# Six places instead of four for the cached values, the next inputs split one item later, and two fetches moved ahead of the last key store

## The chip, the cores and the metric

The kernel runs on the 8 cores of one Trainium2 chip as one launch. The time is the device time of the slowest core in microseconds (us): 763.24 us, median of 3 runs (762.84 to 765.26). The engines are PE (TensorE matmuls, PEld its weight loads), DVE (VectorE), ACT (ScalarE), POOL (GpSimd) and SP (SyncE, whose queue issues most transfers).

## The reference, cut to what matters

One step of a hybrid decoder layer over a prompt of 2048 positions and over 8 samples of 8 positions, each sample with 8192 cached positions:

```python
p = x @ w_in                                  # columns: q | k | v | forget gates | pool channels
logf = log_sigmoid(f_logit + b_f)
qc = cumsum(logf);  kc = concat(kc_past, qc)  # per head
s = q.k * HEAD_DIM**-0.5 + qc[t] - kc[s]      # causal
att = softmax(s) @ v                          # keys and values: paged cache, then this step's
pool, new_pool = multi_pool(u, ...)           # windows 2, 4, 8, 16
x1 = layer_norm(ALPHA * x + concat(att, pool) @ w_out)
ff, new_conv = conv_ffn(x1, ...)
x2 = layer_norm(ALPHA * x1 + ff)
```

Outputs are x2, k, v, logf, new_pool and new_conv, for the prompt and for the samples. Products are made in three matmuls on two-part operands: each float32 operand is split into a rounded part (`_hi`, made by a copy on ACT) and the remainder (`_lo`, a subtraction on DVE), and hi·hi, lo·hi and hi·lo are summed (lines L146 to L148).

## The kernel before, in words

There are three stages. Stage A (`stage_project`, names with `A_`) projects q, k, v and gates, attends over the cached positions of this core's sample, and runs to about 347 us. Stage B (`stage_attention`, `B_`) is the causal attention of the prompt, by heads. Stage C (`C_`) is the feed-forward part. The change lies in stage A and in the hand-over from A to B.

**Items.** After this core's own q and pool channels, stage A goes through 60 items, k = 0 to 59, written as (gi, j): eight groups `gi` of inputs, each with eight items (six in the last two). An item with j < 4 is half a tile of values and gates (24 matmuls into `A_ps_b`), one with j of 4 or more is a block of keys (24 matmuls into `A_ps_a`), about 3.0 us either way. Groups 0 to 5 go in order; the last two groups are mixed: (6,1), (6,3), (6,4), (6,5), (7,1), (7,3), (6,6), (6,7), (7,4) to (7,7). All engines walk the same list, each with its share of every item in program order, so an instruction that waits holds up all that stands behind it on its engine.

**The next group's inputs.** `load_x` (SP, L352, 1024 KB into `A_x_raw`) is issued at j = 7, behind that item's key store `store_k` (L403). Its split is in two halves: `x_round` (ACT, L634) and `x_rest` (DVE, L809), placed in the list by `X_AT`: behind the items j = 3 and j = 5 of groups 0 to 5 (the first half with j = 3, the second with j = 5), and j = 3 and 4 of group 6. PE waits for the second half (`x_lo_done`, L595) ahead of the first item of each group.

**Cached keys and values.** 32 loads of keys and then 32 of values, 512 KB each, are issued by POOL as indirect DMAs (L1173) into a ring of four places (`cache`, `RING`). Value load u is good for two tiles (`tau`) of the past. It goes through `values_high` (ACT, L726, a copy into one of three buffers `cv_hi`), `values_rest` (DVE, L973, a subtraction in its place of the ring) and `times_v` (PE, L541 and L542, four matmuls). The 64 tiles are spread over the items k = 31 to 57. Load u waits until the tiles of load u-4 are used (`pv_done`):

```python
pool.wait_ge(s["pv_done"], 2 * (old - TAUS // 2) + 2)
```

**The softmax of the past.** In between, for k = 24 to 28, DVE subtracts the maxima (L1004), ACT takes the exponentials (L739), and the probabilities are split (ACT L734, DVE L978).

**The hand-over.** At k = 58 SP writes the gates' rows to memory (L430, four DMAs into `sc_aug`); at k = 59 it stores the last block of keys of pair 1 (L403). Stage B then begins on SP: the second half of the first head's keys (`load_first_keys(1)`, L1253 and L1254), a wait until the gates' rows are stored, the rows of head 0 and of the queries (`load_rows` L1274, `B_qb` L1297), and the keys of head 1 (`load_k`, L1264, L1267), which wait for all stores. PE's first logits (L1357) wait until three gate loads have landed (`q_aug`, 48); for head 1 POOL must first have copied its keys (L1626).

## Time and profile before

| | before |
|---|---|
| median of 3 runs | 763.24 us (762.84 to 765.26) |
| the profiled execution | 758.21 us |
| its span, slowest core (core 2) | 756.1 us |
| spans of the 8 cores | 745.0 to 756.1 us |
| PE busy, core 2 | 690.6 us (91%) |
| DVE, ACT, POOL busy | 491.3, 378.6, 291.6 us |
| DMA over the span | 140.50 MB, 185 GB/s |

The profile is of one execution, on its slowest core; a window `A:B` is in us from the span's start. The profiled execution took 758.21 us, 2.1 us more than its span. In a row of a window there follow its length, the busy time (and count) of PE, PEld, DVE, ACT and POOL, "PEclk", the DMA engines' mean busy share and GB/s. "PEclk" is the granted clock of TensorE as a share of 2.4 GHz, so that a stretch at half is at the level of 1.2 GHz.

### The profile page before, as it was taken

The numbers are of one execution on the slowest core, as the hardware profiler recorded it, in microseconds if no ns is written. First come the engines' busy times: TensorE is split into PE (matmuls) and PEld (weight loads), VectorE is DVE, ScalarE is ACT, GpSimd is POOL, SyncE is SP. The second block draws the span as 40 slices with busy tenths as digits, with TensorE's granted clock in tenths as the row PEclk, the third lists the DMA queues.
The fourth block names the chain that finished last, engine by engine and source line by source line (L and its number), as shares of the span: only waits on it lengthen the run. The fifth ranks groups of instructions, "written<-read, shape, count | busy, mean of one in ns | idle before, by whom it ended". The sixth has DMA issues, their size and how long they took to land. (4 is left out here: it accounts for less than half of the span.)

```text
span 756.1 us, 14168 instructions; the slowest of 8 cores (745.0 to 756.1 us)
## 1 busy us (share of the span) xinstructions
PE 690.6 (91%) x5341; PEld 666.7 (88%) x5341; DVE 491.3 (65%) x864; ACT 378.6 (50%) x728; POOL 291.6 (39%) x408
## 2 busy tenths in 40 slices
PE   3999999999998997998979999969599999999992
PEld 3989999999987996988879999868499999999991
DVE  3656757577657764654736665658879999856515
ACT  4346535443445354412435556745378878755312
POOL 0127222221022332201446666605759776540033
PEclk9999999999999999999989999979799999999997
DMA  8989796775467877828778877052355655336401
GB/s 238 262 212 215 222 266 194 225 210 169 150 181 257 284 216 246 234 74 208 246 213 223 242 188 251 29 178 57 142 164 198 194 171 180 129 123 230 151 2 58
DMA packets 74871, 140.50 MB, mean 186 GB/s; under 512 B 8940, under 2 KB 50444, under 8 KB 74804
## 3 DMA queue, kind: packets, MB, share of 16 engines
q1 hardware_dynamic: 65508, 105.78, 46.4%
q0 software_dynamic: 9296, 33.82, 15.3%
q8 instruction: 43, 0.70, 0.4%
q14 instruction: 24, 0.20, 0.1%
HBM read 115.60 MB, written 23.96 MB: 185 GB/s over the span
## 5 line engine op out<-in xcount | busy, mean ns | idle before, releaser
L146 PE MATMUL C_ps_all<-C_x_hi,C_u_hi 128*128 128x266 f32 x352 | 101.4, 288 | 8.9 <-POOL C_x_lo L2136 8.9
L148 PE MATMUL C_ps_all<-C_x_hi,C_u_lo 128*128 128x266 f32 x352 | 101.2, 288 | 0.0
L147 PE MATMUL C_ps_all<-C_x_lo,C_u_hi 128*128 128x266 f32 x352 | 101.0, 287 | 0.0
L1357 PE MATMUL B_ps_l<-B_qa,B_ka 128*128 128x258 f32 (+2 forms) x256 | 72.2, 305 | 8.9 <-DMA B_kb<-sc_aug 4.9
L1173 POOL DMA_INDIRECT A_cache<-cache_v,A_idx x32 | 34.3, 1072 | 116.4 <-PE A_ps_o L542 103.9
L146 PE MATMUL A_ps_a<-A_x_hi,A_wk_hi 128*128 128x256 f32 (+1 forms) x256 | 76.0, 297 | 1.0 <-DVE A_kst L858 1.0
L146 PEld LDWEIGHTS C_ps_all<-C_x_hi,C_u_hi 128*128 128x128 f32 x352 | 67.2, 191 | 9.3 <-issue 9.3
L148 PE MATMUL A_ps_a<-A_x_hi,A_wk_lo 128*128 128x256 f32 (+1 forms) x256 | 74.1, 290 | 0.0
L147 PE MATMUL A_ps_a<-A_x_lo,A_wk_hi 128*128 128x256 f32 (+1 forms) x256 | 74.1, 289 | 0.0
L1611 POOL TENSOR_TENSOR B_p_lo<-B_p,B_p_hi 128x516 fp32r<-128x516 f32 x45 | 58.3, 1297 | 40.2 <-ACT B_p_hi L1462 40.1
L146 PE MATMUL A_ps_b<-A_wv_hi,A_x_hi 128*128 128x264 f32 (+1 forms) x240 | 69.8, 291 | 2.4 <-DVE A_wv_lo L825 1.8
L1173 POOL DMA_INDIRECT A_cache<-cache_k,A_idx x32 | 32.0, 999 | 100.0 <-PE A_ps_t L491 68.6
L1358 PE MATMUL B_ps_l<-B_qb,B_kb 68*128 68x258 f32 (+5 forms) x256 | 68.1, 288 | 0.0
L147 PE MATMUL A_ps_b<-A_wv_lo,A_x_hi 128*128 128x264 f32 (+1 forms) x240 | 67.9, 283 | 0.0
L148 PE MATMUL A_ps_b<-A_wv_hi,A_x_lo 128*128 128x264 f32 (+1 forms) x240 | 67.8, 283 | 0.0
L147 PEld LDWEIGHTS C_ps_all<-C_x_lo,C_u_hi 128*128 128x128 f32 x352 | 67.3, 191 | 0.0
L148 PEld LDWEIGHTS C_ps_all<-C_x_hi,C_u_lo 128*128 128x128 f32 x352 | 67.1, 191 | 0.0
L2006 DVE TENSOR_TENSOR C_u_lo<-C_u_raw,C_u_hi 128x1024 fp32r<-128x1024 f32 x44 | 59.4, 1349 | 10.7 <-ACT C_u_hi L1867 10.7
L1357 PEld LDWEIGHTS B_ps_l<-B_qa,B_ka 128*128 128x128 f32 x256 | 50.3, 197 | 10.7 <-DMA B_kb<-sc_aug 5.5
L941 DVE TENSOR_TENSOR A_kt_lo<-A_ps_t,A_kt_hi 128x512 fp32r<-128x512 f32 x64 | 41.2, 685 | 26.5 <-ACT A_kt_hi L702 26.4
L1450 ACT ACTIVATE B_p<-B_ps_l 128x516 f32<-128x516 f32 x56 | 33.7, 603 | 41.1 <-PE B_ps_l L1358 36.6
L973 DVE TENSOR_TENSOR A_cv_lo<-A_cache,A_cv_hi 128x1024 fp32r<-128x1024 f32 x32 | 38.9, 1223 | 21.5 <-ACT A_cv_hi L726 20.7
(301 smaller groups left out, 2292.2 us busy)
## 6 DMA issues: line engine op xcount, KB each, us to landing
C_u_raw<-w_up_t SPq DMA_DIRECT2D x44, 512.0 KB, 4.4
C_wd_raw<-w_down_t SPq DMA_DIRECT2D x16, 704.0 KB, 4.2
sc_v<-A_vst SPq DMA_DIRECT2D x12, 768.0 KB
sc_k<-A_kst SPq DMA_DIRECT2D x16, 512.0 KB, 4.2
A_x_raw<-x_prev SPq DMA_DIRECT2D x7, 1024.0 KB
B_ka<-sc_k SPq DMA_DIRECT2D x26, 256.0 KB
B_va<-sc_v SPq DMA_DIRECT2D x8, 768.0 KB, 6.7
B_vl<-sc_v SPq DMA_DIRECT2D x8, 768.0 KB, 9.5
```

The costliest lines, as they stand in the source:

```text
L146: nc.tensor.matmul(out, a_hi, b_hi, start=first, stop=False)
L147: nc.tensor.matmul(out, a_hi, b_lo, start=False, stop=False)
L148: return nc.tensor.matmul(out, a_lo, b_hi, start=False, stop=last)
L941: nc.vector.tensor_tensor(kt_lo[:, tau % 2, :], ps_t[:, tau % 2, :], kt_hi[:, tau % 2, :].bitcast(F32), ALU.subtract)\
L973: nc.vector.tensor_tensor(cv_lo[:, b, :], cache[:, b, :], cv_hi[u % VR][:, :].bitcast(F32), ALU.subtract)\
L1173: pool.indirect_dma_start(cache[:, load % RING, :], None, src, bass.IndirectOffsetOnAxis(ap=idx[:, u:u + 1], axis=0))\
L1357: nc.tensor.matmul(out, ka[b][:, keys], qa[:, h, cols], start=True, stop=False, skip_group_check=True)
L1358: last = nc.tensor.matmul(out, kb[b][rows, keys], qb[rows, h, cols], start=False, stop=not masked, skip_group_check=True)
L1450: last = nc.scalar.activation(p_all[:, i % RA, :, :], ps_l[:, n % BANKS, :, 0:QC], ACT.Exp, scale=SCALE)
L1611: last = nc.gpsimd.tensor_tensor(p_lo[:, i % RP, :, :], p_all[:, i % RA, :, :], p_hi[:, i % RP, :, :].bitcast(F32), ALU.subtract)
L2006: nc.vector.tensor_tensor(u_lo[:, n % UR, :, :], u_raw[:, n % UR, :, :], u_hi[:, n % UR, :, :].bitcast(F32), ALU.subtract)\
```

## The change

It has three parts.

1. **Six places.** Value loads go round six places, `V_PLACE = (4, 0, 1, 2, 3, 5)`: the four of the ring, place 4 over the pool inputs `ut` (free once `own_stored` and `pooled_done` are reached) and place 5 over `kt_hi` (free after the last batch of keys, `qk_done`). Load u waits for the tiles of load u-6. Buffers that lay there move: `o_rows`, the gates' temporaries `gmag` to `gtot` and `cs` to the softmax's rows `st`, `ch` beside `cbias`.
2. **Later split.** The halves of the next inputs are placed by `((4, 6), (4, 5))`: behind j = 4 and 6 in groups 0 to 5, and at (6,4) and (6,5) in group 6, where the second half (`X_EARLY`) goes ahead of the item's own split of keys.
3. **Hand-over.** At k = 59 SP issues the second half of the first head's keys, waits for the gates' rows, and issues their three loads, all ahead of the last key store.

```diff
-    X_AT = ((3, 5), (3, 4))
+    X_AT = ((4, 6), (4, 5))
+    X_EARLY = (GROUPS - 2, 5)
...
+    V_PLACE = (4, 0, 1, 2, 3, 5)
+    V_RING = len(V_PLACE)
...
+    def value_in(u):
+
+        return 16 * ((TAUS // 2 // RING if value_place(u) < RING else 0) + u // V_RING + 1)
...
+        raw = [cache[:, r, :] for r in range(RING)] + [m.alias(f"cv_raw{i}", [P, 2 * AW], F32, a)[:, :] for i, a in enumerate((ut_at, slot5_at))]
+        low = [cv_lo[:, r, :] for r in range(RING)] + [m.alias(f"cv_low{i}", [P, 2 * AW], F32R, a)[:, :] for i, a in enumerate((ut_at, slot5_at))]
...
             for k, (gi, j) in enumerate(ITEMS):
+                if k == len(ITEMS) - 1:
+                    keep["load_first_keys"](1)
+                    keep["load_gates"]()
...
             def values_high(u):
-                load = TAUS // 2 + u
-                act.wait_ge(cache_in[load % RING], 16 * (load // RING + 1))
+                act.wait_ge(cache_in[value_place(u)], value_in(u))
...
+                if (gi, j) == X_EARLY:
+                    x_round(gi + 1, 1)
...
-                if j in X_AT[gi == GROUPS - 2] and gi + 1 < GROUPS:
+                if j in X_AT[gi == GROUPS - 2] and gi + 1 < GROUPS and (gi, j) != X_EARLY:
...
-                if load >= RING:
-                    old = load - RING
-                    if old < TAUS // 2:
-                        pool.wait_ge(s["t_done"], 2 * old + 2)
+                if load < TAUS // 2:
+                    src, u, place = io["cache_k"], load, load % RING
+                    if load >= RING:
+                        pool.wait_ge(s["t_done"], 2 * (load - RING) + 2)
+                else:
+                    src, u = io["cache_v"], load - TAUS // 2
+                    place = value_place(u)
+                    if u >= V_RING:
+                        pool.wait_ge(s["pv_done"], 2 * (u - V_RING) + 2)
+                    elif place < RING:
+                        pool.wait_ge(s["t_done"], 2 * (TAUS // 2 - RING + place) + 2)
+                    elif u == 0:
+                        pool.wait_ge(s["own_stored"], 48)
+                        pool.wait_ge(s["pooled_done"], G)
                     else:
-                        pool.wait_ge(s["pv_done"], 2 * (old - TAUS // 2) + 2)
+                        pool.wait_ge(s["qk_done"], BATCHES)
...
+        def load_gates():
+
+            nc.sync.wait_ge(keep["stores"]["aug_stored"], dict(keep["stage_a_stores"])["aug_stored"])
+            load_rows(0, 0)
+            nc.sync.dma_start(qb[HD:AUG, :, :].bitcast(F32), sc["aug"][:, 0:4, SEQ - QC:].rearrange("h k t -> k h t")).then_inc(s["q_aug"], 16)
+            load_rows(0, 1)
...
-            load_first_keys(1)
-            sp.wait_ge(keep["stores"]["aug_stored"], stores["aug_stored"])
-            load_rows(0, 0)
-            sp.dma_start(qb[HD:AUG, :, :].bitcast(F32), sc["aug"][:, 0:4, SEQ - QC:].rearrange("h k t -> k h t")).then_inc(s["q_aug"], 16)
-            load_rows(0, 1)
```

The order of the DVE's instructions across the items (3,3) to (3,6), before (A_x_lo is the remainder of the next inputs, A_cv_lo of cached values, A_kst of keys, A_st the scores of the past, A_pr the probabilities):

```order
L973 TENSOR_TENSOR A_cv_lo<-A_cache,A_cv_hi_108 128x1024 [waits A_cv_hi_done]
L809 TENSOR_TENSOR A_x_lo<-A_x_raw,A_x_hi 128x4x256 [waits A_x_hi_done]
L858 TENSOR_TENSOR A_kst<-A_ps_a,A_kst 128x256 [waits A_k_hi_done]
L998 COPY A_mb<-A_ps_s 128x64 [waits A_spread]
L1000 TENSOR_TENSOR A_pn<-A_sn,A_mb 8x64 [waits A_spread_out]
L1004 TENSOR_TENSOR A_st<-A_st,A_mb 128x512 x2
L973 TENSOR_TENSOR A_cv_lo<-A_cache,A_cv_hi_109 128x1024 [waits A_cv_hi_done]
L858 TENSOR_TENSOR A_kst<-A_ps_a,A_kst 128x256 [waits A_k_hi_done]
L1004 TENSOR_TENSOR A_st<-A_st,A_mb 128x512 x2
L978 TENSOR_TENSOR A_pr<-A_st,A_pr 128x8x64 [waits A_p_hi_done] x2
L809 TENSOR_TENSOR A_x_lo<-A_x_raw,A_x_hi 128x4x256 [waits A_x_hi_done]
L858 TENSOR_TENSOR A_kst<-A_ps_a,A_kst 128x256 [waits A_k_hi_done]
```

The same place on DVE after the change:

```order
L993 TENSOR_TENSOR A_cv_lo<-A_cache,A_cv_hi_110 128x1024 [waits A_cv_hi_done]
L829 TENSOR_TENSOR A_x_lo<-A_x_raw,A_x_hi 128x4x256 [waits A_x_hi_done]
L878 TENSOR_TENSOR A_kst<-A_ps_a,A_kst 128x256 [waits A_k_hi_done]
L1024 TENSOR_TENSOR A_st<-A_st,A_mb 128x512 x2
L998 TENSOR_TENSOR A_pr<-A_st,A_pr 128x8x64 [waits A_p_hi_done] x2
L878 TENSOR_TENSOR A_kst<-A_ps_a,A_kst 128x256 [waits A_k_hi_done]
L1024 TENSOR_TENSOR A_st<-A_st,A_mb 128x512 x2
L829 TENSOR_TENSOR A_x_lo<-A_x_raw,A_x_hi 128x4x256 [waits A_x_hi_done]
```

The second half of the inputs, for which PE waits at the start of group 4, now stands behind one more block of keys and two more subtractions of scores.

ACT's order around the items (6,3) to (6,5), before (A_x_hi is the rounded part of group 7's inputs, A_cv_hi that of cached values):

```order
L634 CAST A_x_hi<-A_x_raw 128x4x256 [waits A_a_done,A_x_in1]
L726 CAST A_cv_hi_109<-A_cache 128x1024 [waits A_pv_done,A_cache_in3]
L694 CAST A_kst<-A_ps_a 128x256 [waits K_k_stored0,A_a_done]
L634 CAST A_x_hi<-A_x_raw 128x4x256 [waits A_a_done,A_x_in1]
L726 CAST A_cv_hi_107<-A_cache 128x1024 [waits A_pv_done,A_cache_in0]
L694 CAST A_kst<-A_ps_a 128x256 [waits A_a_done]
```

The same place on ACT after the change:

```order
L744 CAST A_cv_hi_110<-A_cv_raw_127 128x1024 [waits A_pv_done,A_cache_in5]
L713 CAST A_kst<-A_ps_a 128x256 [waits K_k_stored0,A_a_done]
L653 CAST A_x_hi<-A_x_raw 128x4x256 [waits A_a_done,A_x_in1]
L744 CAST A_cv_hi_108<-A_cv_raw_126 128x1024 [waits A_pv_done,A_cache_in4]
L653 CAST A_x_hi<-A_x_raw 128x4x256 [waits A_a_done,A_x_in1]
L713 CAST A_kst<-A_ps_a 128x256 [waits A_a_done]
```

The copy of one value load, and a block of keys, come out from behind the first half of the inputs; the second half stays ahead of the last block of keys of (6,5).

SP's order at the hand-over, before (sc_aug holds the gates' rows, sc_k the keys, B_ka and B_kb are stage B's key buffers):

```order
L430 DMA sc_aug<-A_ch 16x8x128 x3
L403 DMA sc_k<-A_kst 128x4x256 [waits A_a_out]
L1253 DMA B_ka_166<-sc_k 64x1024 [waits K_k_stored0]
L1254 DMA B_kb_167<-sc_k 64x1024
L1274 DMA B_kb_167<-sc_aug 6x1024 [waits K_aug_stored]
L1297 DMA B_qb<-sc_aug 4x8x258
L1274 DMA B_kb_167<-sc_aug 6x1024
L1264 DMA B_ka_162<-sc_k 64x1024 [waits K_v_stored1,K_own_stored,K_v_stored0,K_stored,K_k_stored1,A_a_done]
```

The same place on SP after the change:

```order
L449 DMA sc_aug<-A_ch 16x8x128 x3
L1296 DMA B_ka_170<-sc_k 64x1024 [waits K_k_stored0]
L1297 DMA B_kb_171<-sc_k 64x1024
L1280 DMA B_kb_171<-sc_aug 6x1024 [waits K_aug_stored]
L1286 DMA B_qb<-sc_aug 4x8x258
L1280 DMA B_kb_171<-sc_aug 6x1024
L419 DMA sc_k<-A_kst 128x4x256 [waits A_a_out]
L1307 DMA B_ka_166<-sc_k 64x1024 [waits K_v_stored1,K_own_stored,K_v_stored0,K_stored,K_k_stored1,A_a_done]
```

Five loads and the wait for the gates' rows have moved ahead of the last key store, and the keys of head 1 still follow it.

## Rows read from the trace of the kernel before

**Rows 1.** The page: busy time of each engine; then spans and clocks of two cores.

```profile
PE 690.6 (91%) x5341; PEld 666.7 (88%) x5341; DVE 491.3 (65%) x864; ACT 378.6 (50%) x728; POOL 291.6 (39%) x408
...
core 1: 754.6 us, clock 0.969
core 2: 756.1 us, clock 0.966
```

**Rows 2.** PE's waits, core 2, 0 to 400 us: total us, times, longest.

```profile
PE A_ps_o L541 <- DVE A_cv_lo L973: 7.1, 5, 3.2
...
PE A_ps_b L146 <- DVE A_x_lo L809: 0.5, 1, 0.5
```

**Rows 3.** Timeline of PE, core 2: start, duration, [idle before <- releaser].

```profile
212.49 0.39 PE L146 MATMUL A_ps_b<-A_wv_hi,A_x_hi 128*128 128x256 f32 x1 [0.52 <-DVE A_x_lo L809]
...
230.43 0.50 PE L541 MATMUL A_ps_o<-A_cv_hi,A_pr 128*128 128x512 f32 x1 [2.42 <-DVE A_cv_lo L973]
...
290.90 0.50 PE L541 MATMUL A_ps_o<-A_cv_hi,A_pr 128*128 128x512 f32 x1 [0.98 <-DVE A_cv_lo L973]
...
298.11 0.50 PE L541 MATMUL A_ps_o<-A_cv_hi,A_pr 128*128 128x512 f32 x1 [3.15 <-DVE A_cv_lo L973]
...
303.99 0.29 PE L146 MATMUL A_ps_b<-A_wv_hi,A_x_hi 128*128 128x264 f32 x1
...
349.93 0.36 PE L1357 MATMUL B_ps_l<-B_qa,B_ka 128*128 128x258 f32 x1 [3.32 <-issue]
```

**Rows 4.** Timelines of POOL and ACT, core 2: value loads, copies.

```profile
216.79 0.94 POOL L1173 DMA_INDIRECT A_cache<-cache_v,A_idx  x1 [3.54 <-PE A_ps_o L542]
220.66 0.94 POOL L1173 DMA_INDIRECT A_cache<-cache_v,A_idx  x1 [2.93 <-PE A_ps_o L542]
...
228.07 1.04 ACT L726 CAST A_cv_hi<-A_cache 128x1024 fp32r<-128x1024 f32 x1 [3.92 <-DMA A_cache<-cache_v,A_idx]
...
294.81 1.04 ACT L634 CAST A_x_hi<-A_x_raw 128x1024 fp32r<-128x1024 f32 x1 [4.82 <-DMA A_x_raw<-x_prev]
```

**Rows 5.** Windows, core 2: us, busy of PE, PEld, DVE, ACT, POOL, then clock.

```profile
231.10:235.50 4.40, 4.40 (x26) 4.39 (x25) 4.40 (x4) 1.05 (x1) 0.00 (x0) 0.64 0.91 309
236.80:239.80 3.00, 3.00 (x26) 3.00 (x25) 1.23 (x1) 0.10 (x1) 1.87 (x2) 1.00 0.56 176
...
298.70:303.20 4.50, 4.50 (x26) 4.50 (x25) 3.10 (x4) 0.27 (x1) 0.00 (x0) 0.62 0.01 5
...
349.90:354.90 5.00, 4.97 (x29) 5.00 (x30) 2.28 (x4) 0.00 (x0) 1.24 (x2) 0.66 1.02 255
210.00:330.00 120.00, 111.09 (x760) 101.81 (x759) 76.22 (x114) 51.28 (x96) 31.23 (x29) 0.97 0.73 225
```

**Rows 6.** Timeline of DVE, core 2, at group 4's start and at (6,4).

```profile
211.22 1.22 DVE L809 TENSOR_TENSOR A_x_lo<-A_x_raw,A_x_hi 128x1024 fp32r<-128x1024 f32 x1
212.35 0.42 DVE L858 TENSOR_TENSOR A_kst<-A_ps_a,A_kst 128x256 fp32r<-128x256 f32 x1
212.68 1.28 DVE L1004 TENSOR_TENSOR A_st<-A_st,A_mb 128x512 f32<-128x512 f32 x2
...
296.83 1.23 DVE L973 TENSOR_TENSOR A_cv_lo<-A_cache,A_cv_hi 128x1024 fp32r<-128x1024 f32 x1 [5.59 <-ACT A_cv_hi L726]
```

**Rows 7.** Hand-over, core 2: timelines of SP, POOL, PE; key stores' us to landing.

```profile
335.53 2.49 SPq L430 DMA_DIRECT2D sc_aug<-A_ch  x4
341.84 0.36 SPq L403 DMA_DIRECT2D sc_k<-A_kst  x1
...
343.80 0.48 SPq L1274 DMA_DIRECT2D B_kb<-sc_aug  x1
...
352.49 1.04 POOL L1626 CAST B_ka<-B_ka 64x1024 fp32r<-64x1024 f32 x1 [3.61 <-DMA B_kb<-sc_aug]
358.93 0.28 PE L1357 MATMUL B_ps_l<-B_qa,B_ka 128*128 128x258 f32 x1
...
sc_k<-A_kst SPq DMA_DIRECT2D x5, 512.0 KB, 3.5
```

More of the change, by code:

```diff
@@ L268, in stage_project @@
                                enumerate((("mx", P), ("dg", 64), ("mb", P), ("sm", P), ("rec", P)), 2))
+        ch = m.alias("ch", [P, 4, P], F32R, m.at)
         cbias = m.sb("cbias", [P, TAUS, H])
@@ L315, in stage_project @@
         own_in = [m.sem(f"own_in{i}") for i in range(XQ)]
-        cache_in = [m.sem(f"cache_in{r}") for r in range(RING)]
+        cache_in = [m.sem(f"cache_in{r}") for r in range(V_RING)]
         FIRST_K = MAXW
@@ L533, in times_v @@
             def times_v(tau):
-                load, ch = TAUS // 2 + tau // 2, tau // CHUNK
+                place, ch = value_place(tau // 2), tau // CHUNK
                 pe.wait_ge(s["cv_lo_done"], tau // 2 + 1)
@@ L541, in times_v @@
                 nc.tensor.matmul(ps_o[:, :], probs, cv_hi[tau // 2 % VR][:, values], start=tau == 0, stop=False, skip_group_check=True)
-                last = nc.tensor.matmul(ps_o[:, :], probs, cv_lo[:, load % RING, values], start=False, stop=False, skip_group_check=True)
+                last = nc.tensor.matmul(ps_o[:, :], probs, low[place][:, values], start=False, stop=False, skip_group_check=True)
                 last.then_inc(s["pv_done"], 1)
@@ L725, in values_high @@
                     act.wait_ge(s["pv_done"], 2 * (u - VR) + 2)
-                nc.scalar.copy(cv_hi[u % VR][:, :], cache[:, load % RING, :]).then_inc(s["cv_hi_done"], 1)
+                nc.scalar.copy(cv_hi[u % VR][:, :], raw[value_place(u)]).then_inc(s["cv_hi_done"], 1)
             def probs_high(c):
@@ L970, in values_rest @@
             def values_rest(u):
-                b = (TAUS // 2 + u) % RING
+                place = value_place(u)
                 dve.wait_ge(s["cv_hi_done"], u + 1)
-                nc.vector.tensor_tensor(cv_lo[:, b, :], cache[:, b, :], cv_hi[u % VR][:, :].bitcast(F32), ALU.subtract)\
+                nc.vector.tensor_tensor(low[place], raw[place], cv_hi[u % VR][:, :].bitcast(F32), ALU.subtract)\
                     .then_inc(s["cv_lo_done"], 1)
@@ L1091, in vector @@
                     key_batch(b)
+                if (gi, j) == X_EARLY:
+                    x_rest(gi + 1, 1)
                 if j < 4:
@@ L1126, in vector @@
                         values_rest(u)
-                if j in X_AT[gi == GROUPS - 2] and gi + 1 < GROUPS:
+                if j in X_AT[gi == GROUPS - 2] and gi + 1 < GROUPS and (gi, j) != X_EARLY:
                     x_rest(gi + 1, X_AT[gi == GROUPS - 2].index(j))
@@ L1164, in gpsimd @@
                         .then_inc(s["wk_lo_done"], 1)
-                if load >= RING:
-                    old = load - RING
-                    if old < TAUS // 2:
-                        pool.wait_ge(s["t_done"], 2 * old + 2)
-                    else:
-                        pool.wait_ge(s["pv_done"], 2 * (old - TAUS // 2) + 2)
-                src, u = (io["cache_k"], load) if load < TAUS // 2 else (io["cache_v"], load - TAUS // 2)
-                pool.indirect_dma_start(cache[:, load % RING, :], None, src, bass.IndirectOffsetOnAxis(ap=idx[:, u:u + 1], axis=0))\
-                    .then_inc(cache_in[load % RING], 16)
+                if load < TAUS // 2:
[4 more added lines that the diff above has]
+                    src, u = io["cache_v"], load - TAUS // 2
+                    place = value_place(u)
+                    if u >= V_RING:
[5 more added lines that the diff above has]
+                        pool.wait_ge(s["pooled_done"], G)
+                    else:
+                        pool.wait_ge(s["qk_done"], BATCHES)
+                pool.indirect_dma_start(raw[place], None, src, bass.IndirectOffsetOnAxis(ap=idx[:, u:u + 1], axis=0))\
+                    .then_inc(cache_in[place], 16)
         return Stage(sync, tensor, scalar, vector, gpsimd)
@@ L1244, in tail_bank, with load_rows @@
             return (ps_o if i % 2 else ps_m)[:, 0:256].rearrange("p (b a d) -> p b a d", b=2, a=2)[:, :, a, :]
+        def load_rows(h, half):
+            b, keys = h % KB, slice(half * HALF, (half + 1) * HALF)
+            nc.sync.dma_start(kb[b][HD:BOTH, keys].bitcast(F32), sc["aug"][h, 4:10, keys]).then_inc(k_in[b][half] if h else s["q_aug"], 16)
+        def load_gates():
[3 more added lines that the diff above has]
+            load_rows(0, 1)
         def load_first_keys(half):
@@ L1269, in load_k @@
                     load_rows(h, half)
-            def load_rows(h, half):
-                b, keys = h % KB, slice(half * HALF, (half + 1) * HALF)
-                sp.dma_start(kb[b][HD:BOTH, keys].bitcast(F32), sc["aug"][h, 4:10, keys]).then_inc(k_in[b][half] if h else s["q_aug"], 16)
             def load_v(pair, half):
```

13 lines of the change are left out of this document (8 added, 5 removed).

## The prediction

> **What bounds the kernel now.** The page comes first: PE is busy for 690.6 of 756.1 us on core 2 and beside its weight loads (88%) no engine is above 65% [rows 1]. So the time is PE's matmuls plus what PE waits, plus what matmuls lose where the clock is at its lower level; an edit that adds no matmul can only move the last two. Core 2 is the slowest core, core 1 is 1.5 us shorter [rows 1].
>
> PE's waits up to 400 us are read next, as the change lies there. Five waits for the remainder of cached values come to 7.1 us, and only one of the hand-overs between groups waits for the remainder of the inputs, 0.5 us [rows 2]. The timeline of PE places them: 2.42 us at 230.43, 0.98 at 290.90 and 3.15 at 298.11 before value matmuls, and 3.32 at 349.93 before the first logits of stage B [rows 3]. The other two value waits are 7.1 - 6.55 = 0.55 together and are left as they are.
>
> The windows tell what a wait costs besides itself. Behind the wait of 2.42 us, 26 matmuls of an item take 4.40 us at a mean clock of 0.64; the same 26 take 3.00 at 1.00 [rows 5]. Part of that stretch was at the lower level, 1.2 GHz, and PE had idled ahead of it. Behind the wait of 3.15 us the item takes 4.50 at 0.62, and the first 5.00 us of logits run at 0.66 [rows 5]. So each of the three long waits is followed by a loss of about 1.4 to 1.5 us. Behind the short ones at 212.49 and 290.90 there is none: over 210 to 330 us the mean clock is 0.97, which is 120 x 0.03 = 3.6 us in all, and the two stretches hold 4.40 x 0.36 + 4.50 x 0.38 = 3.3 of it [rows 5].
>
> Then who was late. At 230.43 it is a transfer: the copy at 228.07 was released by its value load, issued at 216.79, so 11.3 us from issue to use [rows 4]. At 298.11 it is not: the subtraction at 296.83 waited 5.59 us for ACT [rows 6], whose copy stood behind the copy of the next inputs, which at 294.81 had waited 4.82 us for their transfer [rows 4]. ACT works in program order, so a late input held up a value that was there.
>
> **Part 1, six places.** Nothing is added on an engine: the same 32 loads, copies and subtractions. Loads are a tile pair apart, 220.66 - 216.79 = 3.9 us [rows 4], so each, freed two loads earlier, is issued 7.7 us earlier. Lateness to cure is 2.42 and 0.98 us; both go, with the 1.40 of clock behind the first (4.40 - 3.00): **-4.80** (bounds -4.80 and 0, if loads issued earlier only land slower: the DMA share is 0.73 over 210 to 330 us but 0.91 at 309 GB/s in 231 to 235 [rows 5]). I take the lower end, as 7.7 us is three times the largest lateness. The two loads that now come before the softmax of the past lie beside it; if they delayed a key load they would cost up to their own 3.9 us each, which is within the upper bound taken for the range. The moved gate buffers and the moved rows add no instruction: 0.
>
> Here a rule speaks against this part. The row shows 11.3 us from issue to use. The Trainium skill (DMA: Bandwidth & Descriptors, Anatomy of one DMA — SWDGE (gpsimd) path) gives about 2.0 us and bytes over 436e3 per us, which makes an estimate of 3.2 us for a load of 512 KB. By it four places were enough, the late values had another cause, and the sum would lack the -4.80; the trace does not agree at this place, and the measurement decides.
>
> **Part 2, the later split, in group 6.** The value copy leaves its place behind the inputs' copy, so the 3.15 us at 298.11 and the 4.50 - 3.00 = 1.50 of clock go: **-4.65**. What is late next is the input itself. PE starts group 7 at 303.99 now [rows 3]; without 0.98, 3.15 and 1.50 it asks at 298.4. The inputs land at about 294.8 as before [rows 4], since their issue follows the same key store. After that come a copy of 1.04, a value copy of 1.04 and the second half's copy of 1.04 [rows 4], then the subtraction of 1.22 [rows 6]: 294.8 + 3.1 + 1.2 = 299.1, or 299.4 where DVE fits a value's subtraction in between. The new wait is **+1.0** (bounds 0.3, if the value copy has been done before, and 3.15, if the old wait only moves).
>
> **Part 2, the other groups.** In group 4 the second half was done at 211.22 + 1.22 = 212.44 and PE waited 0.52 for it. Now one block of keys and two subtractions of scores come first; they take from 212.35 to 212.68 + 1.28 = 213.96 [rows 6], so **+1.6** (bounds 0, if DVE catches up, and 1.7). The wait becomes 2.1 us. Of a clock loss behind it, 1.40 was seen after 2.42 and none after 0.98; I take half, **+0.7** (0 to 1.4). In the other five hand-overs PE waits for no input now; DVE idles 120 - 76 = 44 us over some 32 items [rows 5], 1.4 us an item, more than the 1.22 of the moved subtraction; as that is a mean over full and empty items, I take **+0.2** for all five together (bounds 0, and 1.2 in each of groups 5 and 6, the other two among the value loads).
>
> **Part 3, hand-over.** Five DMAs move ahead of the key store on SP's queue, with a wait for the gates' rows that now holds the store. The rows' stores are issued by 338.02; they have landed by 343.80, where the first load now starts behind store and keys [rows 7]. Between them I take the key store's 3.5 us to landing [rows 7] from the last of the four issues, 335.53 + 0.75 x 2.49 + 3.5 = 340.9. The loads start 2.9 us earlier and so does the first logit, 0.4 us after PE has finished its last matmul of stage A at 349.93 - 3.32 = 346.61: 3.32 becomes 0.4, and the 5.00 x (1 - 0.66) = 1.7 of clock, which I set at 1.5 by the two items above, goes: **-4.4** (bounds 0 for 343.8, and -4.8 for 338.0). What the store pays: three loads of about 0.4 us from 340.9 end at 342.0, against its start at 341.84 [rows 7], so 0.2 later. Behind it come head 1's keys and POOL's copy, which ends at 352.49 + 1.04 = 353.5, while PE asks at 358.93 - 4.4 = 354.5 [rows 7]: still covered, by 0.8 us. If that is gone, the excess comes back as a wait.
>
> **The sum.** -4.80 - 4.65 + 1.0 + 1.6 + 0.7 + 0.2 - 4.4 = **-10.35 us**. The profiled execution took 758.21, so about 747.9 in such an execution; that one is 5.0 below the median of 763.24. Made against the median: **752.9 us**. Other cores have waits of the same kinds, so I let core 2 stay the slowest.
>
> **The rivals.**
> - *Values stay late.* Loads are bound by what the DMA engines move, and an earlier issue lands no earlier, or the transfer was not the cause. (By the rule of the Trainium skill cited above it would be the latter.) For it: share 0.91 and 309 GB/s where the first value is late. Against: 0.56 and 176 GB/s one item later, 0.73 in the mean [rows 5]. Without -4.80: 757.7 us.
> - *The hand-over's wait is replaced,* by late gate rows or by the keys of head 1, whose cover is only 0.8 us. Against: the store is held 0.2 us at most if rows land at 340.9. Without -4.4: 757.3 us.
> - *Slower: every hand-over waits for the split.* The place is the first item of each of seven groups, where copy and subtraction of the second half, 1.04 + 1.22, stand in PE's way, with about 1.45 of clock behind: 7 x 3.7 = 26 us. Against the gains of 4.80 + 4.65 + 4.4 = 13.85 that makes 763.24 + 12 = 775 us. It decides at 13.85 / 7 = 2.0 us a group. For it: group 4 has nothing in hand already. Against: five of the groups wait for no input now, and DVE is 64% busy there [rows 5].
> - *No change:* the waits taken away were covered by others, as DVE or the core that ends last; 763 us. The trace speaks against it, since PE's idle time ends at named releasers that the edits move.
>
> **How the numbers follow.** Forecast 0.72 (its own bounds, with parts 1 and 3 at the values taken: 749.3 to 758.1), values late 0.10, hand-over replaced 0.07, no change 0.05, slower by the splits 0.06. The range of 746.5 to 760 holds the forecast with its bounds, the first two rivals, and some 2 us for a gain that other cores or a full clock may add; outside are the last two and some of the first. A measurement of this kernel tells about 0.3%, 2.3 us, from no change: faster than 760.9 gets 0.88, within 0.06, slower 0.06.
>
> **What would show it.** In the new profile: no wait for the remainder of values above 0.5 us in 225 to 295; the wait before the value matmuls of (6,4) gone and one of about 1 us before group 7's first item; about 2 us before group 4's, for the remainder of the inputs; the first logits within 1 us of the last matmul of stage A; of the three stretches at a clock of 0.62 to 0.66 none left where they were, and one new one at most, behind group 4's start. It is wrong if waits for the inputs' remainder total over 6 us, if the value waits stay, or if head 1's logits wait for POOL.

## The result and the profile after

The changed kernel takes 760.83 us (median of 21 runs, 756.4 to 772.27) against 765.29 us of the kernel before on the same chips (21 runs, 761.34 to 791.34): a ratio of 0.994, 95% interval 0.9917 to 0.9964. That is 4.6 us faster, with the interval from 2.8 to 6.4. The forecast was 10.35 us, so the sign was right and the size was not. The ratios leave out executions in which one die ran at a lower clock, which the medians include. The slowest of eight cores counts, and in the profiled execution their spans lie between 747.6 and 759.1 us; so the ratios tell how much, and the traces tell where.

The profiled execution of after took 761.17 us; its slowest core is now core 1 (759.1 us), and core 2 has 757.1. PE's work is the same: 690.1 us on core 1 against 690.6 on core 2 before [rows 1]. The rows below are of core 2 in both profiles. PE's waits of core 2, 0 to 400 us, in total, times, longest:

```profile
PE A_ps_b L146 <- DVE A_x_lo L829: 4.0, 3, 2.1
PE B_ps_m L1409 <- DVE B_top L1558: 2.0, 1, 2.0
...
PE B_ps_m L146 <- DVE B_vt L1604: 1.8, 1, 1.8
...
PE A_ps_o L560 <- DVE A_cv_low L993: 1.7, 2, 1.2
...
PE B_ps_l L1390 <- DMA B_qb<-B_mrow: 0.8, 1, 0.8
```

The 7.1 us for cached values [rows 2] have become 1.7 (and 0.2 for a wait as before), the 3.3 before stage B's logits are gone, and in their place stand 4.0 us for the inputs' remainder and two waits in stage B that were 0 (`B_vt`) and 0.9 (`B_top`). The timeline of PE places them:

```profile
214.71 0.39 PE L146 MATMUL A_ps_b<-A_wv_hi,A_x_hi 128*128 128x256 f32 x1 [2.06 <-DVE A_x_lo L829]
...
236.04 0.50 PE L560 MATMUL A_ps_o<-A_cv_hi,A_pr 128*128 128x512 f32 x1 [0.50 <-DVE A_cv_low L993]
...
250.29 0.39 PE L146 MATMUL A_ps_b<-A_wv_hi,A_x_hi 128*128 128x256 f32 x1 [0.41 <-DVE A_x_lo L829]
...
299.39 0.50 PE L560 MATMUL A_ps_o<-A_cv_hi,A_pr 128*128 128x512 f32 x1 [1.20 <-DVE A_cv_low L993]
301.67 0.59 PE L146 MATMUL A_ps_b<-A_wv_hi,A_x_hi 128*128 128x264 f32 x1 [1.54 <-DVE A_x_lo L829]
...
345.18 0.36 PE L1390 MATMUL B_ps_l<-B_qa,B_ka 128*128 128x258 f32 x1
...
347.67 0.39 PE L146 MATMUL B_ps_m<-A_wv_hi,A_x_hi 128*128 128x256 f32 x1 [1.77 <-DVE B_vt L1604]
359.17 0.69 PE L1409 MATMUL B_ps_m<-K_ident,B_top 128*128 128x128 f32 x2 [1.97 <-DVE B_top L1558]
368.53 0.39 PE L1390 MATMUL B_ps_l<-B_qa,B_ka 128*128 128x258 f32 x1 [0.79 <-DMA B_qb<-B_mrow]
```

These answer to [rows 3]. 214.71 is group 4's start (0.52 before), 250.29 group 5's, 301.67 group 7's first item (no wait before). The waits of 2.42, 0.98 and 3.15 us are gone. The first logits stand at 345.18 without a wait, 4.75 us earlier than the 349.93 of before. But the matmul that stood at 367.89 in before stands at 368.53 here: 23 us later the whole lead is lost (further on it comes back and goes again, see what stays open, below). Windows (columns as in [rows 5]) show the clock behind the waits:

```profile
214.70:219.40 4.70, 4.69 (x25) 4.67 (x26) 1.48 (x3) 1.26 (x3) 0.00 (x0) 0.64 0.62 138
301.60:307.30 5.70, 5.63 (x25) 5.64 (x26) 1.48 (x3) 0.00 (x0) 0.00 (x0) 0.50 0.45 167
...
347.60:352.60 5.00, 4.93 (x28) 4.93 (x29) 3.09 (x7) 0.00 (x0) 0.00 (x0) 0.66 0.86 170
359.10:369.10 10.00, 9.14 (x62) 7.99 (x63) 6.86 (x16) 0.81 (x3) 2.07 (x2) 0.84 0.87 252
```

An item of 24 matmuls, 3.0 us at 1.00 [rows 5], took 4.70 behind group 4's wait and 5.70, all at 1.2 GHz, behind the two waits ahead of group 7. The 5.00 us behind the wait for `B_vt` run at 0.66, as the 5.00 behind the first logits' wait did in before [rows 5]: that loss has moved and has not gone.

### The profile page after: what moved, and what is told of

Read it like the earlier page. It is cut to its first block and busy times, and to the rows that moved or that the text cites. A ratio compares the mean times of both kernels' runs of the same rounds, so it can differ in the third digit from the quotient of the medians.

```text
span 759.1 us, 14167 instructions; the slowest of 8 cores (747.6 to 759.1 us)
## 1 busy us (share of the span) xinstructions
PE 690.1 (91%) x5341; PEld 665.4 (88%) x5341; DVE 490.2 (65%) x864; ACT 378.2 (50%) x728; POOL 288.2 (38%) x408
## 5 line engine op out<-in xcount | busy, mean ns | idle before, releaser
L146 PE MATMUL A_ps_b<-A_wv_hi,A_x_hi 128*128 128x264 f32 (+1 forms) x240 | 71.4, 298 | 6.0 <-DVE A_x_lo L829 4.0
L1204 POOL DMA_INDIRECT A_cache<-cache_k,A_idx x32 | 30.3, 948 | 101.3 <-PE A_ps_t L510 69.7
L146 PEld LDWEIGHTS A_ps_b<-A_wv_hi,A_x_hi 128*128 128x128 f32 x240 | 46.6, 194 | 8.9 <-DVE A_x_lo L829 5.6
L721 ACT CAST A_kt_hi<-A_ps_t 128x512 fp32r<-128x512 f32 x64 | 34.5, 591 | 39.7 <-PE A_ps_s L523 39.7
```

The costliest lines, as they stand in the source:

```text
L146: nc.tensor.matmul(out, a_hi, b_hi, start=first, stop=False)
L721: nc.scalar.copy(kt_hi[:, tau % 2, :], ps_t[:, tau % 2, :]).then_inc(s["kt_hi_done"], 1)
L1204: pool.indirect_dma_start(raw[place], None, src, bass.IndirectOffsetOnAxis(ap=idx[:, u:u + 1], axis=0))\
```

## The experiments

All kernels are variants of the changed one, timed in 5 rounds against the kernel before on the same chip. In short (median, ratio with its 95% interval):

| variant | median us | ratio |
|---|---|---|
| the change | 760.83 | 0.994 (0.9917 to 0.9964) |
| six places alone | 763.82 | 0.9968 (0.9937 to 0.9998) |
| later split alone | 765.98 | 0.9999 (0.9972 to 1.0026) |
| hand-over alone | 763.14 | 0.9966 (0.9927 to 1.0005) |
| six places and hand-over | 759.58 | 0.9921 (0.9894 to 0.9949) |
| the same, split later in group 6 alone | 757.97 | 0.9924 (0.9896 to 0.9952) |
| that, gates' rows alone ahead of the store | 759.78 | 0.9911 (0.9876 to 0.9947) |
| that, inputs ahead of the key store | 754.69 | 0.9864 (0.9823 to 0.9905) |
| group 6 alone, store first, then rows | 760.03 | 0.992 (0.9878 to 0.9961) |
| inputs first, tail stores earlier | 754.9 | 0.9866 (0.9815 to 0.9917) |
| the same, store first | 755.27 | 0.9877 (0.9817 to 0.9936) |
| inputs first, tail earlier, values copied first | 751.1 | 0.982 (0.9779 to 0.986) |
| the same, head 0's values behind the row | 753.26 | 0.9908 (0.9873 to 0.9942) |

The intervals are 0.25 to 0.5% wide to each side, so neighbours in this table are often not told apart by their times; what is concluded below rests on rows, and where on times it says so.

### One part at a time

**Six places alone.** The split and SP's order are put back:

```diff
-    X_AT = ((4, 6), (4, 5))
-    X_EARLY = (GROUPS - 2, 5)
+    X_AT = ((3, 5), (3, 4))
+    X_EARLY = None
...
-                if k == len(ITEMS) - 1:
-                    keep["load_first_keys"](1)
-                    keep["load_gates"]()
...
+            load_first_keys(1)
+            load_gates()
             sp.wait_ge(keep["last_done"], keep["last_n"])
```

> The six places alone, split and hand-over as before. Theory A (the places give what was worked out, the other two parts give nothing or cost): PE's waits for the remainder of values lose the ones that a transfer ended (2.42 us and 0.98 us on core 2 of before) with 1.4 us of clock; the one behind the late inputs at (6,4), about 3 us, stays; 3 to 5 us less than before. Theory B (the gain of the whole change is that of the hand-over, the places only move loads): no difference, within 1 us of before.

Measured: 0.9968, 2.4 us faster, less than half of the 4.8 that the forecast took for this part. The two transfer-ended waits are gone as expected, but the wait at (6,4), 3.15 at most on core 2 before, is now 5 us or more on six of the eight cores, up to 8.8. On three cores a wait for values of 1.3, 2.0 or 4.2 us stands one group earlier too; on the last of these the values had landed, and their copy stood behind a copy of group 6's inputs that had waited 4.1 us. On core 1, timelines of PE, SP and ACT:

```profile
299.88 0.80 PE L557 MATMUL A_ps_o<-A_cv_hi,A_pr 128*128 128x512 f32 x1 [8.74 <-DVE A_cv_low L990]
...
279.12 1.63 SPq L368 DMA_DIRECT2D A_x_raw<-x_prev  x1
...
296.58 1.05 ACT L650 CAST A_x_hi<-A_x_raw 128x1024 fp32r<-128x1024 f32 x1 [9.60 <-DMA A_x_raw<-x_prev]
297.53 1.04 ACT L741 CAST A_cv_hi<-A_cv_raw 128x1024 fp32r<-128x1024 f32 x1
```

ACT stood idle 9.60 us for the inputs, which took 17.5 us from issue to copy, and the value copy stood behind it; then PE waited 8.74. Over the eight cores, issue to copy is 12.2 us in before and 14.7 here (the mean of the same two rows on each core). In the variants with four places it is 12.2, 12.4 and 12.8, in those with six and the inputs' load in its old place 13.8 to 15.3. So with six places group 7's inputs take 1 to 3 us longer in the mean of the cores, which neither theory had; these are single executions, in which one core differs from another by more (9.9 to 17.5). Why is left open: the value loads are issued at the same distances around the inputs' issue in both.

**The later split alone.** Four places and the old order on SP; only the new `X_AT` and `X_EARLY` stay, with `V_PLACE = (0, 1, 2, 3)`.

> The later split alone, four places and the hand-over as before. Theory A: group 4 starts with a wait of about 2.1 us for the inputs' remainder and a stretch at a lower clock behind it (1.4 us), group 5 with 0.4, group 7 with 1 to 2.5 us and a stretch behind it; against that 3.15 and 1.5 us are gone at (6,4) on those cores that had them: 0 to 4 us slower than before. Theory B (as the prediction had it): group 7's wait is 1.0 us with no stretch behind it, 2 us faster than before.

Measured: 0.9999 (0.9972 to 1.0026), no difference. Core 2's waits, 195 to 400 us:

```profile
PE A_ps_b L146 <- DVE A_x_lo L826: 3.3, 3, 2.1
PE A_ps_o L557 <- DVE A_cv_lo L990: 3.1, 4, 2.0
```

The 3.15 at (6,4) is gone, and 3.3 us for the inputs stand for it, 2.0 to 2.1 of these at group 4's start on every core. Theory A's lower end; with four places the later split pays for itself and no more. Theory B's 2 us are within the interval's end (2.1), but the waits speak against it.

**The hand-over alone.** Four places, the old split, the new order on SP.

> The hand-over alone, four places and the split as before. Theory A: the first logits come 3.3 us earlier behind stage A's last matmul, the last key store lands 5 to 6 us after its issue instead of 3.5, and ACT's copy of the tail values, which waits for that landing, holds PE: new waits for B_vt, B_top and the queries' row sum to 3 us within the first 30 us of stage B; within 1.5 us of before in the end. Theory B: the 3.3 us and the clock behind them are kept: 4 to 5 us faster.

Measured: 0.9966 (0.9927 to 1.0005), so 2.6 us faster, between the two theories, and theory A's bound of 1.5 us missed. The rows are those of A. On core 3 the waits from 335 to 400 us, then SP's rows of the last key store and of the first load that waits for it, then ACT:

```profile
PE B_ps_m L146 <- DVE B_vt L1604: 2.0, 1, 2.0
PE B_ps_l L1390 <- DMA B_qb<-B_mrow: 1.9, 1, 1.9
...
343.82 0.38 SPq L419 DMA_DIRECT2D sc_k<-A_kst  x1
350.09 0.45 SPq L1307 DMA_DIRECT2D B_ka<-sc_k  x1
...
350.10 0.43 ACT L1514 CAST B_vt<-B_ps_m 128x128 fp32r<-128x128 f32 x2 [4.10 <-DMA sc_k<-A_kst]
```

The store takes 6.3 us to land. ACT's copy of the tail values `B_vt` waits for that landing; PE waits for the copy's remainder.

**Six places and the hand-over, without the later split.** Only `X_AT` and `X_EARLY` go back.

> Six places and hand-over, split as before, so the whole change without its second part. Theory A (the later split costs): as fast as the whole change or up to 4 us faster, no wait of 2 us at group 4, but the wait of some 3 us at (6,4) is back on the cores whose inputs land late. Theory B (the later split gains 2 us): 2 us slower than the whole change, some 7 to 9 us faster than before only if the hand-over's gain is kept.

Measured: 0.9921 (0.9894 to 0.9949), against 0.994 for the whole change: theory A's direction, though the intervals overlap. Group 4's wait is 0.5 on all cores, and the wait at (6,4) is 3.8 to 8.6 us. So, by the rows, with six places the later split takes a long wait away in group 6 and costs in groups 4 and 5; by the times the two nearly cancel.

### Where the split is needed

**Later split in group 6 alone**, with six places and the hand-over as in the change:

```diff
-    X_AT = ((4, 6), (4, 5))
+    X_AT = ((3, 5), (4, 5))
```

> Six places and the hand-over as in the change, the later split in group 6 alone; groups 0 to 5 split where they did before. Theory A (the split is needed only where six places delay the inputs, in group 6): group 4 starts with a wait of 0.5 us and no stretch at a lower clock, group 5 with none, the value wait at (6,4), 4 to 9 us with six places and the old split, is under 0.5; group 7 still waits 2 to 3 us for values and inputs. 2 to 4 us faster than the whole change, 7 to 9 faster than before. Theory B (what group 4 loses is made up by a wait later): as the whole change, within 1 us.

Measured: 0.9924 (0.9896 to 0.9952). By its time it is not told apart from the whole change. In the rows, groups 4 and 5 are as expected (0.5 and none on all cores), but ahead of group 7 the waits are up to 4.8 us for values and up to 1.5 for inputs, the longest not on the same core. Core 0, waits from 195 to 330 us and ACT's timeline:

```profile
PE A_ps_o L560 <- DVE A_cv_low L993: 4.1, 2, 3.6
PE A_ps_b L146 <- DVE A_x_lo L829: 2.1, 2, 1.5
...
294.79 1.04 ACT L653 CAST A_x_hi<-A_x_raw 128x1024 fp32r<-128x1024 f32 x1 [4.11 <-DMA A_x_raw<-x_prev]
295.75 1.04 ACT L744 CAST A_cv_hi<-A_cv_raw 128x1024 fp32r<-128x1024 f32 x1
```

Expectation A missed there: on core 0 PE arrives at the value matmuls ahead of group 7 at 294.5 where it came at 297.9 in the whole change. The inputs, though issued 3.7 us earlier, were copied only about 2 us earlier (294.79 against 296.74), and PE waits for them. The split has moved the queue behind the inputs by one item, it has not removed it.

**Inputs ahead of the key store.** As the next variant below (gates' rows alone ahead of the last store), and at j = 7 SP issues `load_x` before `store_k`:

```diff
+                if j == 7 and gi + 2 < GROUPS:
+                    load_x(gi + 2)
                 if j in (5, 7):
                     store_k(gi, (j - 4) // 2)
...
-                if j == 7 and gi + 2 < GROUPS:
-                    load_x(gi + 2)
```

> As the run with the gates' rows alone ahead of the store, and the next inputs' load is issued ahead of the key store of j = 7 in place of behind it. Theory A (group 7 waits because its inputs land some 14 us after their issue, behind a store of 512 KB): inputs land 1 to 2.5 us earlier, group 7's wait and the value wait ahead of it fall from 2.7 to about 0.5 us and the stretch at a lower clock behind goes: 2 to 4 us faster than the run beside it. Theory B (the inputs share the transfer engines with the value loads, so the order on SP's queue changes nothing): no difference, waits as there.

Measured: 0.9864 (0.9823 to 0.9905), 754.69 us against 759.78 beside it on the same chip. The longest wait for values up to 330 us is 0.5 us on four cores and 2.0 to 3.7 on the other four; those for inputs stay at 1.2 to 1.5. So part of A's gain: four cores are cured, four are not.

**Values copied first.** As the variant with the tail's stores earlier (below), and in item (6,4) ACT's value copy goes ahead of the inputs' first half:

```diff
+                late = (gi, j) == (GROUPS - 2, 4)
-                if j in X_AT[gi == GROUPS - 2] and gi + 1 < GROUPS and (gi, j) != X_EARLY:
+                if j in X_AT[gi == GROUPS - 2] and gi + 1 < GROUPS and (gi, j) != X_EARLY and not late:
...
                         values_high(u)
+                if late:
+                    x_round(gi + 1, 0)
```

> As the run with the tail's stores earlier, and in item (6,4) ACT copies the cached values before the first half of group 7's inputs. Theory A (at group 7 the values wait only because their copy stands behind an input that has not landed): the wait for values ahead of group 7, 0.5 to 3.7 us by core, is 0.5 on all, that for the inputs' remainder takes up to the same time over (1 to 4 us) on the cores whose inputs land late, with the stretch at a lower clock behind it; 0 to 1.5 us faster than the run beside it. Theory B (both waits have one cause, the landing): no difference in the sum of the two.

Measured: 0.982 (0.9779 to 0.986), 751.1 us, the fastest kernel here, 3.8 us below the one beside it. No core waits for values ahead of group 7, and for inputs 0.3 us on five cores, up to 2.1 on two. Theory A, and better than expected: the value copy no longer stands behind the landing, and the two halves of the inputs follow each other. The waits taken away explain about 0.9 us on six of the cores; where the rest of the 3.8 comes from was not measured. The clock may be part of it: on two late cores of the kernel beside it, pairs of waits (1.97 and 1.54, 3.02 and 1.53 us) were followed by an item at 0.62 and 0.50, and the single waits of 2.13 and 1.92 on the late cores here by one at 1.00, in one execution each.

### The hand-over

**Gates' rows alone ahead of the store**, as with the split in group 6 alone, but the second half of the first head's keys (512 KB) behind the store again:

```diff
                 if k == len(ITEMS) - 1:
-                    keep["load_first_keys"](1)
                     keep["load_gates"]()
...
+            load_first_keys(1)
             sp.wait_ge(keep["last_done"], keep["last_n"])
```

> As the run with the later split in group 6 alone, but only the gates' rows stay ahead of the last key store; the second half of the first head's keys goes behind it again. Theory A (the key store lands late because 512 KB of key loads stand ahead of it, and PE's new waits in stage B hang on that landing): the store lands 3.5 to 4.5 us after its issue in place of 6, the wait for B_vt goes from 0.9 to 1.8 us to under 0.5, and those for B_top and the queries' row fall by 1 us each; 1 to 3 us faster than that run. Theory B (the DVE and the queries' row are late by themselves, whatever the store does): the same waits, no difference.

Measured: 0.9911 (0.9876 to 0.9947), not told apart by its time. Core 2, SP and ACT, then PE's waits from 335 to 400 us:

```profile
338.66 0.38 SPq L419 DMA_DIRECT2D sc_k<-A_kst  x1
...
342.71 0.44 SPq L1306 DMA_DIRECT2D B_ka<-sc_k  x1
...
352.70 0.43 ACT L1514 CAST B_vt<-B_ps_m 128x128 fp32r<-128x128 f32 x2 [8.94 <-DMA sc_v<-B_vt]
...
PE B_ps_l L1390 <- DMA B_qb<-B_mrow: 2.8, 2, 2.0
PE B_ps_m L1409 <- DVE B_top L1558: 2.8, 1, 2.8
```

The store lands in 4.05 us, on six of eight cores in 3.3 to 4.1, and there `B_vt` has no wait; on the other two it lands in 4.9 and 5.5 and the wait is 1.0 and 1.5. That half of theory A holds. The other half does not: `B_top` still waits 2.3 to 3.4 us on all cores. ACT's next copy names what it hangs on, the landing of the first tail values' store (`sc_v<-B_vt`).

**Store first, then rows, then keys**, with the split in group 6 alone:

```diff
-                if k == len(ITEMS) - 1:
-                    keep["load_first_keys"](1)
-                    keep["load_gates"]()
...
+            load_gates()
+            load_first_keys(1)
             sp.wait_ge(keep["last_done"], keep["last_n"])
```

> As the run with the later split in group 6 alone, but the last key store goes out first, then the gates' rows, then the second half of the first head's keys. Theory A (the store's landing sets stage B's first 30 us): the first logits come about 1 to 2 us later than with the rows ahead, yet the waits for B_vt, B_top and the queries' row are as small as before the change; in the end within 1 us of the run with the gates' rows ahead of the store, and faster than the one with keys and rows ahead. Theory B (the first logits' time is what counts): 1.5 to 2 us slower than both.

Measured: 0.992 (0.9878 to 0.9961). The store lands in 2.9 to 3.3 us on all cores, `B_vt` waits nowhere, the first logits wait 0.8 to 1.8 us for the rows, and `B_top` still waits 2.0 to 3.9. In the end the time is that of the two beside it: where the hand-over's 3 us wait, before or after the first logits, changes nothing that can be measured.

**Tail stores one load earlier**, on top of the inputs first:

```diff
             load_k(1, 0)
-            load_k(1, 1)
             store_tail(0)
             store_tail(1)
+            load_k(1, 1)
```

> As the run with the inputs' load ahead of the key store, and the stores of the first two blocks of tail values are issued one load earlier on SP, between the two halves of head 1's keys. Theory A (PE's wait for B_top stands behind ACT's copy of the third tail block, which waits until the second block's store has landed): the wait for B_top, 2.1 to 3.1 us in all eight cores, falls by 1 to 2.5 us, and the queries' row comes earlier by as much; 1 to 2 us faster than that run, unless head 1's second half of keys is now late. Theory B (B_top waits for the DVE's own work): the wait stays above 2 us.

Measured: 0.9866 (0.9815 to 0.9917), no gain over 0.9864. `B_top` is down to 0.2 to 1.3 us, as theory A says, and the next wait has come up to take the whole of it. Core 1, PE's waits from 335 to 400 us, and SP:

```profile
PE B_ps_l L1390 <- DMA B_qb<-B_mrow: 5.1, 1, 5.1
...
345.00 0.37 SPq L1320 DMA_DIRECT2D B_va<-sc_v  x1
345.41 0.62 SPq L1320 DMA_DIRECT2D B_vl<-sc_v  x1
...
350.41 1.57 SPq L1347 DMA_DIRECT2D B_qb<-B_mrow  x2
```

The queries' row is a transfer of 1 KB for each part. It is issued at 350.41, PE goes on at 358.88, and ahead of it on SP's queue stand two loads of 768 KB. The Trainium skill (DMA: Bandwidth & Descriptors, Queues, rings and completion order) says that SP's transfers share one queue row, whose rings each DMA engine takes in order. These runs agree: a small transfer behind 1.5 MB took 8.5 us, and a store behind 512 KB of loads took 4.8 to 6.3 us on 21 of 24 cores (the change, the hand-over alone, the split in group 6 alone; 3.5 or 3.6 on one core of each) instead of 2.9 to 3.5.

**The same, with the store first.** Both edits together.

> As the run with the tail's stores earlier, but the last key store goes out ahead of the gates' rows as well. Theory A: key store lands within 2.3 to 3.3 us, B_vt has no wait on any core, the first logits wait about 1 us for the gates' rows; within 1 us of the run beside it. Theory B (the first logits' time is what counts): 1 to 2 us slower than it.

Measured: 0.9877 (0.9817 to 0.9936), the same. The store lands in 2.9 to 3.5 us on seven cores (4.0 on one), `B_vt` and the first logits are about as theory A expects (2.0 us of wait on one core), and the queries' row waits 3.5 to 6.1 us.

**Head 0's values behind the queries' row**, on top of the values copied first:

```diff
             load_k(2, 1)
-            load_v(0, 0)
             store_tail(2)
...
                 if h == 0:
+                    load_v(0, 0)
                     store_tail(3)
```

> As the run with the values copied ahead in item (6,4), and SP issues the first half of head 0's values (two loads of 768 KB) behind the first queries' row instead of ahead of it. Theory A (the 3.3 us that the hand-over freed come back at the first thing on SP's queue that is still late; there it is the queries' row, 8 us from its issue to PE, behind 1.5 MB of values): the wait for the queries' row, about 5 us on seven cores, falls to under 2.5 us, no new wait for values above 1 us; 2 to 4 us faster than that run. Theory B (the row is late because the maxima that make it are late): the wait stays at 5 us.

Measured: 0.9908 (0.9873 to 0.9942), 753.26 us on other chips, where the kernel before took 761.27: less gained than with the ratio of 0.982 that it builds on. For the row of head 0 theory A is shown: its wait is 0.2 to 0.9 us. But then the row of head 1 comes late: PE waits 3.0 to 8.8 us for it on all eight cores. Core 0, PE's wait line from 335 to 400 us, then SP and PE:

```profile
PE B_ps_l L1393 <- DMA B_qb<-B_mrow: 8.4, 2, 8.1
...
348.14 1.57 SPq L1349 DMA_DIRECT2D B_qb<-B_mrow  x2
...
351.27 0.37 SPq L1330 DMA_DIRECT2D sc_v<-B_vt  x1
359.28 0.32 SPq L1323 DMA_DIRECT2D B_va<-sc_v  x1
...
363.00 1.43 SPq L1349 DMA_DIRECT2D B_qb<-B_mrow  x2
...
373.50 0.58 PE L1393 MATMUL B_ps_l<-B_qa,B_ka 128*128 128x258 f32 x1 [8.11 <-DMA B_qb<-B_mrow]
```

SP waits from 351.6 to 359.28 until the tail's last store has landed, and head 1's row goes out at 363.00.

## Why the prediction was wrong

The sign, the edits' places and most of the waits named were right. Three steps were not. On core 2, for which the sum was made, they take back all of it. Of the 5.95 us of parts 1 and 2, group 6 takes 4.45 and the other groups 1.2, as worked out below, which leaves 0.3; PE begins the last block of keys at 336.43 where it began at 336.34. The 4.4 of the hand-over are gone at the matmul that stood at 367.89 and stands at 368.53. The core's span was 756.1 us [rows 1] and is 757.1, but this agreement is in part luck, as the lead comes back and goes once more in between. The measured 4.6 us is of the slowest core of each run, and so the step "I let core 2 stay the slowest" failed too: core 1 ends last in the profile of after. How the 4.6 us divide among the cores was not measured, as each profile is one execution.

**Part 1, "both go" (-4.80).** On core 2 the step held: the wait before the values of group 4's last item is 0.50 instead of 2.42, with no lower clock behind it, and the 0.98 is gone. By the rule that was weighed against it four places would have been enough; the loads' lateness was real, since six places removed it. "Nothing is added on an engine" is true, but the price at nothing was not: with six places group 7's inputs took 1 to 3 us longer from issue to copy in the mean of the cores, where part 2 says that they "land at about 294.8 as before", and alone the part is worth 2.4 us. On core 2 itself they took 13.3 us against 13.2 and were copied at 296.08, 1.3 us late, because they were issued 1.2 us later. The forecast looked for a price at the value loads themselves and at the keys before them, not at the other large transfer of the same stretch.

**Part 2, group 6 (-4.65 and +1.0).** The wait of 3.15 and its stretch went, but the new wait was mis-sized. The forecast had the inputs ready at 299.1 with one subtraction behind the last copy and no loss of clock. ACT and DVE of core 2 after the change:

```profile
296.08 1.05 ACT L653 CAST A_x_hi<-A_x_raw 128x1024 fp32r<-128x1024 f32 x1 [1.73 <-DMA A_x_raw<-x_prev]
297.04 1.04 ACT L744 CAST A_cv_hi<-A_cv_raw 128x1024 fp32r<-128x1024 f32 x1
297.99 1.04 ACT L653 CAST A_x_hi<-A_x_raw 128x1024 fp32r<-128x1024 f32 x1
...
298.11 1.22 DVE L993 TENSOR_TENSOR A_cv_low<-A_cv_raw,A_cv_hi 128x1024 fp32r<-128x1024 f32 x1 [3.30 <-ACT A_cv_hi L744]
299.26 2.35 DVE L829 TENSOR_TENSOR A_x_lo<-A_x_raw,A_x_hi 128x1024 fp32r<-128x1024 f32 x2
```

PE asked at 300.13, which is 298.9 without the 1.20 before it, near the 298.4 worked out (though that time leaves out what group 4 gains and costs by the forecast's own terms, 3.8 and 2.3 us). The copies run as written, in a row from the landing. But DVE takes its instructions in order too: the value's subtraction stands ahead of both halves of the inputs, so three subtractions follow from 298.11 to 301.61, not one. The value copy is itself behind the first half, which adds a wait of 1.20 for values that the sum did not have. 1.20 + 1.54 of wait and 5.70 - 3.0 = 2.7 of clock are 5.4 us, against the +1.0 of the forecast: with the -4.65 that is +0.8 instead of -3.65. On core 0, which had no wait of 3 us at (6,4) before, it is a plain loss.

**Part 2, the other groups (+2.3 and +0.2).** Group 4's wait is 2.06, as worked out (2.1); the stretch behind it cost the whole 1.7 of 4.70 - 3.0 where half, 0.7, was taken. That is beyond the bound of 1.4 too. (On other cores the same wait of 2.05 us was followed by 0.64 or 0.65 on five and by 1.00 on two.) Group 5 waits 0.41 where 0.2 was taken. So this mechanism was right and its clock term was mis-sized. The slower rival (every group waits) happened in three groups of seven, 4.0 us and two stretches, and did not decide.

**Part 3, hand-over (-4.4).** The loads start earlier as forecast and the first logits came without a wait. Two sentences failed: that the store pays 0.2 us, and that what is late next is head 1's keys. Rows of SP and ACT after the change:

```profile
340.63 0.38 SPq L419 DMA_DIRECT2D sc_k<-A_kst  x1
346.55 0.45 SPq L1307 DMA_DIRECT2D B_ka<-sc_k  x1
...
346.56 0.43 ACT L1514 CAST B_vt<-B_ps_m 128x128 fp32r<-128x128 f32 x2 [3.64 <-DMA sc_k<-A_kst]
...
357.17 0.43 ACT L1514 CAST B_vt<-B_ps_m 128x128 fp32r<-128x128 f32 x2 [9.83 <-DMA sc_v<-B_vt]
```

The store starts when it can, but lands 5.9 us after its issue instead of 3.6 (341.84 to 345.43 before), behind five loads of the same queue. All that waits for stores, head 1's keys and the tail's stores with them, is then 1.1 us later than before in absolute time, while PE is 4.75 us earlier. PE meets the difference in its next three waits: 1.77, then 1.0 more for `B_top`, then 0.79 for the queries' row. The 1.5 us of clock counted in the -4.4 moved behind `B_vt` (0.66 as before), and the stretch behind `B_top` ran at 0.84. So the forecast's sign of one new stretch at most missed too: there are four, behind group 4's wait, group 7's two, `B_vt` and `B_top`. From the first logits to the matmul at 368.53 core 2 takes 23.35 us where it took 17.96: 3.6 more in waits and about 1.9 in clock.

Nor is the whole lead of 4.75 us at the first logits the hand-over's. Its wait was 3.3 of it; for the rest, the last block of keys of stage A ran at 0.54 of the clock in before, behind a wait of only 0.3 us, and at 1.00 after. This stretch stands on cores 0, 2 and 6 in before and on 1 and 5 after, so it is not put down to the change. Core 2 before:

```profile
336.40:340.10 3.70, 3.70 (x21) 3.70 (x20) 1.87 (x9) 0.00 (x0) 0.64 (x4) 0.54 0.28 71
```

The rival "the hand-over's wait is replaced" had the right outcome for most of the gain and the wrong place. The runs with the hand-over in three orders show that each cure moves the wait to the next transfer of SP's queue. The part alone is worth 2.6 us by its median, with an interval that reaches to none.

Alone the parts give 2.4, 0.0 and 2.6 us, 5.0 in sum, and together 4.6: they add up, within intervals of 2 to 3 us each.

**What stays open:** why six places delay the inputs, as the loads are issued at the same distances; and which waits beyond 370 us in stage B follow from the change, as they differ by core in every run. On core 2 they decide what is left: before waits 3.63 us at 386.83 for a later head's gates' row, with the next 5 us at 0.55 of the clock, and from there the kernel after is again 4 to 5 us ahead, until it waits 2.07 us for such a row at 417.31, with the next 5 us at 0.50. The DMA share in these stretches is 1.00 and 1.02. In stage C the kernel after is 0.3 to 1.0 us behind.

## What to carry to other kernels

Before a stall that ends on one queue is counted as gain, list every later instruction that waits for a transfer of that queue: the store that five loads (512 KB and the rows) passed here came some 2 us later, not the 0.2 of their issue times, and small transfers behind large ones paid most (8.5 us for a row behind 1.5 MB). A step moved later is to be priced with all that now stands ahead of it on each in-order engine that it passes, and with the clock behind the wait. When deeper prefetch takes its waits away, look for the other large transfer in the same stretch; here the cheapest cure was to issue that one ahead of a store and to let no copy queue behind its landing.
